# Two-layer hybrid decoder trunk: a new order of the first loads and of two scans, and the sum of the rotary parts moved from GpSimd to VectorE

**Profile.** One profiled execution on the slowest core, in us unless ns is written; L12 is line 12 of the kernel. 1 busy time (PEld: TensorE's weight loads), 2 busy tenths in 40 slices (PEclk: granted clock), 3 DMA queues, 4 the chain that ended last, 5 costly groups with the idle time before them and its releaser, 6 DMA issues.

```text
span 2082.8 us, 35305 instructions; the slowest of 8 cores (2070.5 to 2082.8 us)
## 1 busy us (share of the span) xinstructions
PE 1789.9 (86%) x12136; PEld 920.9 (44%) x12136; DVE 1019.5 (49%) x1726; ACT 844.8 (41%) x1398; POOL 302.6 (15%) x328
## 2 busy tenths in 40 slices
PE   1685888778999999987778888888877999999997
PEld 0232433333444444433555555555553344444443
DVE  0343443445445455455546656656646554444455
ACT  1554445654211111344555555455567421111133
POOL 1121111111000000001332232232231000000000
PEclk9998899999999999999999989999999999999999
DMA  8922242023253444222000020020020222120113
GB/s 182 190 41 41 42 73 50 1 41 61 46 93 65 76 89 81 41 41 41 2 2 1 1 42 1 2 42 1 2 42 1 41 41 41 31 51 3 39 41 121
DMA packets 20091, 96.15 MB, mean 46 GB/s; under 512 B 1472, under 2 KB 1856, under 8 KB 10704
## 3 DMA queue, kind: packets, MB, share of 16 engines
q0 software_dynamic: 10368, 75.50, 19.7%
q1 hardware_dynamic: 9552, 18.40, 2.7%
HBM read 161.01 MB, written 8.39 MB: 81 GB/s over the span
## 4 chain that ended last, share of the span: by engine, by line
PE 63%; DVE 9%; issue 8%; ACT 7%; POOL 6%; DMA 5%; DVEq 1%; ACTq 0%; POOLq 0%; SPq 0%
PE ps L586 21%; PE ps L595 20%; PE ps L638 3%; PE ps L649 3%; DMA xTs<-xT 3%; PE ps L798 2%; PE ps L734 2%; DMA wsl<-wblk 2%; PE ps L667 2%; PE ps L685 2%; POOL U L1456 2%; DVE U L1211 2%; POOL U L1447 1%; PE ps L577 1%; PE ps L714 1%
## 5 line engine op out<-in xcount | busy, mean ns | idle before, releaser
L595 PE MATMUL ps<-U,wsl 128*128 128x512 bf16 x2048 | 449.2, 379 | 10.9 <-DVE xTs L1125 10.9
L586 PE MATMUL ps<-hTs,wsl 128*128 128x512 bf16 x2048 | 454.2, 382 | 5.0 <-DVE U L1113 4.0
L896 ACT ACTIVATE U<-ps 128x512 f32<-128x512 f32 x256 | 151.8, 596 | 439.5 <-PE ps L586 428.9
L595 PEld LDWEIGHTS ps<-U,wsl 128*128 128x128 bf16 x2048 | 199.5, 98 | 255.4 <-issue 17.0
L586 PEld LDWEIGHTS ps<-hTs,wsl 128*128 128x128 bf16 x2048 | 200.0, 98 | 246.7 <-issue 12.7
L1113 DVE SCALAR_TENSOR_TENSOR U<-ps,U 128x512 bf16<-128x512 f32 x256 | 175.9, 691 | 262.0 <-ACT U L896 261.9
L917 ACT ACTIVATE U<-ps 128x1024 bf16<-128x1024 f32 (+1 forms) x288 | 264.8, 976 | 69.6 <-PE ps L615 56.8
L1125 DVE SCALAR_TENSOR_TENSOR xTs<-ps,modv,xTs 128x512 f32<-128x512 f32 x256 | 192.0, 750 | 202.2 <-PE ps L595 201.4
L638 PE MATMUL ps<-U 128*128 128x129 bf16 x2176 | 161.8, 227 | 51.6 <-DVE U L1211 51.5
L638 PEld LDWEIGHTS ps<-U 128*128 128x128 bf16 x2176 | 142.4, 102 | 83.8 <-issue 65.8
L856 ACT ACTIVATE U<-xTs 128x512 bf16<-128x512 f32 x132 | 80.5, 628 | 130.9 <-DVE xTs L1125 79.6
(11 more groups left out here) (121 smaller groups left out, 1880.6 us busy)
## 6 DMA issues: line engine op xcount, KB each, us to landing
wsl<-wblk POOLq DMA_DIRECT2D x60, 1024.0 KB, 11.9
U<-wblk POOLq DMA_DIRECT2D x12, 1024.0 KB, 8.0
xTs<-xT SPq DMA_DIRECT2D x4, 2048.0 KB, 27.5
outT<-xTs SPq DMA_DIRECT2D x3, 2048.0 KB, 7.0
outT<-xTs SPq DMA_DIRECT2D x4, 512.0 KB, 4.8
U<-pos SPq DMA_DIRECT2D x4, 256.0 KB, 10.5
U<-cst SPq DMA_DIRECT2D x1, 256.0 KB, 4.1
U<-rw SPq DMA_DIRECT2D x1, 128.0 KB, 16.6
```

The source lines that it names most:

```text
L586: m = pe.matmul(PS[b], w1[:, k * 1024 + j * 128:k * 1024 + (j + 1) * 128], hT[:, k, cols(tb)], start=(k == 0), stop=(k == 7))
L595: m = pe.matmul(PS[b], w2[:, j * 1024 + dch * 128:j * 1024 + (dch + 1) * 128], hidb[u % 2][:, j, :], start=(j == 0), stop=(j == 7))
L896: act.activation(msqb[j % 2], PS[b], AF.Square).then_inc(S["msq"].sem, S["msq"].up(l, u, j))
```

**Starting point.**

- median of 3 runs: 2085.2 us (2083.79 to 2085.99)
- the profiled execution: 2083.89 us, span of its slowest core 2082.8 us
- busy: TensorE, VectorE, ScalarE, GpSimd: 1789.9, 1019.5, 844.8, 302.6 us
- 0 to 90 us: TensorE busy, share of the DMA engines: 34.02 us, 0.94
- 280 to 600 us: TensorE, VectorE busy: 279.43, 151.17 us
- 1100 to 1250 us: TensorE, VectorE, GpSimd busy: 125.06, 86.35, 48.32 us
- four loads of a quarter of x, issue to landing, shortest / median / longest: 10.5 / 27.5 / 35.6 us
- sum of the rotation's parts, GpSimd, 128x512: 1280 ns each, 64 of them
- the same line's product of the sine, VectorE, 128x512: 689 ns each

**Task.**

```python
D_MODEL = 1024; BATCH = 8; SEQ = 2048; DEPTH = 2; D_FF = 4096
# layer 0: gated linear attention (4 heads), layer 1: differential attention (8 heads)
def reference(x, c, positions, ...):
    c_act = silu(c)
    for i in range(DEPTH):
        shift_t, scale_t, gate_t, shift_c, scale_c, gate_c = split(c_act @ ada_w[i] + ada_b[i], 6)
        h = rmsnorm(x, norm_g[i, 0]) * (1.0 + scale_t) + shift_t
        y = gla_mixer(h, ...) if i % 2 == 0 else diff_mixer(h, cos, sin, ...)
        x = x + gate_t * y
        h = rmsnorm(x, norm_g[i, 1]) * (1.0 + scale_c) + shift_c
        x = x + gate_c * (square(relu(h @ mlp_w1[i])) @ mlp_w2[i])
    return rmsnorm(x, final_g)

# gla_mixer: q, k, v, r, a = split(h @ w_in); log_a = log_sigmoid(a @ w_a2 + b_a) / 16
#   b = cumsum(log_a) within a chunk; q*exp(b), k*exp(-b); masked scores within the chunk,
#   a state carried from chunk to chunk; rmsnorm, times silu(r), @ w_o
# diff_mixer: q, k, v = split(h @ w_in); q, k = rope_partial(q), rope_partial(k)
#   a = softmax(q1 k1) - lam * softmax(q2 k2), causal; rmsnorm(a @ v), @ w_o
def rope_partial(x, cos, sin):
    x1, x2, rest = x[..., :half], x[..., half:ROPE_DIM], x[..., ROPE_DIM:]
    return concatenate([x1 * cos - x2 * sin, x2 * cos + x1 * sin, rest], axis=-1)
```

**Modification.** At the start the second half of the first block waits until the first quarter of x has landed; the third block waits for the whole second block; the second and the third quarter of x wait for the first and the second half of the third block. The squares of the first two quarters get a buffer each. In the linear attention VectorE's scan ("zs", the cumulative sum of the decay) leaves the item "z" and comes after the mask of the next chunk in the list. In the differential attention VectorE adds the rotation's two parts, directly after the product with the sine, and GpSimd's result operations ("E2") stand a slot later in the list.

```diff
@@ start_tiles
-    out += [("a", 0), ("z", 0, 0)]
-    fill = [("v", 0, 0), ("v", 0, 1), ("ze", 0, 0), ("z", 0, 1), ("v", 0, 2), ...
+    out += [("a", 0), ("z", 0, 0), ("zs", 0, 0)]
+    fill = [("v", 0, 0), ("v", 0, 1), ("ze", 0, 0), ("z", 0, 1), ("zs", 0, 1), ("v", 0, 2), ...
@@ gla_tiles
+            zs = [[("zs", n, 0)], [("zs", n, 1)]]
...
-        mid = early + [("CC", s, 1), ("OI", s, 0), f[0]] + z0 + [("CC", s, 2), ("OI", s, 1), f[1],
+        mid = early + [("CC", s, 1)] + zs[0] + [("OI", s, 0), f[0]] + z0 + [("CC", s, 2)] + zs[1] + [("OI", s, 1), f[1],
@@ att_tiles
             end = (h * PER_HEAD + STEPS.index((J, J))) // 2 + 1
+            put(end + 1, "E2", h, J)
             put(end + 1, "E3", h, J)
...
-    order = {"R": 0, "O": 1, "V": 2, "G": 4, "E4": 5, "E6": 6, "E3": 7, "E5": 8}
+    order = {"R": 0, "E2": 0.5, "O": 1, "V": 2, "G": 4, "E4": 5, "E6": 6, "E3": 7, "E5": 8}
...
-            tiles += av_tiles(av[0]) + items + av_tiles(av[1])
+            tiles += [e for e in items if e[0] == "E2"] + av_tiles(av[0])
+            tiles += [e for e in items if e[0] != "E2"] + av_tiles(av[1])
@@ av_tiles
-    return [("AV", st)] + ([("E1", h, J), ("E2", h, J)] if m == J else [])
+    return [("AV", st)] + ([("E1", h, J)] if m == J else [])
@@ two_squares
-    return nrm == 0 or (nrm == 1 and tb < 3)
+    return (nrm, tb) in ((0, 2), (0, 3), (1, 0), (1, 1), (1, 2))
@@ nsqb
+            if nrm == 0:
+                return Ub(4096 + 512 * k, 512)
@@ nsq_free
+            elif (nrm, tb) == (0, 1):
+                w.wait_ge(S["nsum"], S["nsum"].at(0, 0, k))
@@ by_pool
-            return two_squares(nrm, tb) and k % 2 == 0
+            return (nrm == 0 or two_squares(nrm, tb)) and k % 2 == 0
@@ act_program, project_vtok; the same in dve_program, scale_q
+                if s == 1:
+                    w.wait_ge(S["nsum"], S["nsum"].at(0, 1, 7))
@@ dve_program, rotate
                 dve.tensor_tensor(t2b, PS[b], Sb_[:, cols(tb)], ALU.mult).then_inc(
                     S["t2"].sem, S["t2"].up(h, isk, tb))
+                w.wait_ge(S["t2"], S["t2"].at(h, isk, tb))
+                if h >= 2:
+                    w.wait_ge(S["scm"], S["scm"].at((h - 1) * PER_HEAD - 1))
+                else:
+                    w.wait_ge(S["ymm"], S["ymm"].at(0, 14 + h, 7))
+                dst = kTb if isk else qTb
+                dve.tensor_tensor(dst[:, h % 2, cols(tb)], t1b, t2b, ALU.add).then_inc(
+                    S["qk"].sem, S["qk"].up(h, isk, tb))
@@ dve_program, the walk over the tiles
-                elif kind == "z":
+                elif kind == "zs":
                     decay_sums(*key)
@@ pool_program, load
                 if i == 2:
-                    w.wait_ge(S["d_w10"], 16)
+                    w.wait_ge(S["d_w11"], 16)
                 for half in range(2):
+                    if (i, half) == (0, 1):
+                        w.wait_ge(S["d_x0"], 16)
@@ pool_program
-            def rotated(h, isk, tb):
-                w.wait_ge(S["t2"], S["t2"].at(h, isk, tb))
...
-                pool.tensor_tensor(dst[:, h % 2, cols(tb)], t1b, t2b, ALU.add).then_inc(
-                    S["qk"].sem, S["qk"].up(h, isk, tb))
@@ sp_program
                 if tb == 1:
-                    w.wait_ge(S["d_w11"], 16)
+                    w.wait_ge(S["d_w20"], 16)
                 elif tb == 2:
                     w.wait_ge(S["d_w21"], 16)
```

More of the change, by code:

```diff
@@ L133, in start_tiles @@
     out += norm_tiles(0, 0, 8)
-    out += [("a", 0), ("z", 0, 0)]
-    fill = [("v", 0, 0), ("v", 0, 1), ("ze", 0, 0), ("z", 0, 1), ("v", 0, 2), ("q", 0, 0), ("k", 0, 0), ("v", 0, 3),
+    out += [("a", 0), ("z", 0, 0), ("zs", 0, 0)]
+    fill = [("v", 0, 0), ("v", 0, 1), ("ze", 0, 0), ("z", 0, 1), ("zs", 0, 1), ("v", 0, 2), ("q", 0, 0), ("k", 0, 0), ("v", 0, 3),
             ("ze", 0, 1), ("q", 0, 1), ("k", 0, 1)]
@@ L160, in gla_tiles @@
             z0 = z1 = []
+            zs = [[], []]
         late = {0: [("A", 0, 2, 0), ("A", 0, 2, 1), ("L", 5)],
@@ L1436, in gated @@
                     last.append(("og", (s, j4)))
-            def rotated(h, isk, tb):
-                w.wait_ge(S["t2"], S["t2"].at(h, isk, tb))
[L1440 to L1446, removed]
-                pool.tensor_tensor(dst[:, h % 2, cols(tb)], t1b, t2b, ALU.add).then_inc(
-                    S["qk"].sem, S["qk"].up(h, isk, tb))
-                last.append(("qk", (h, isk, tb)))
             def result_combined(h, J):
@@ L1475, in pool_program @@
                     gated(*key)
-                elif kind == "R":
-                    rotated(*key)
                 elif kind == "E2":
```

**Predicted.** The prediction took transfers to set the end of the start, and engine waits to count in both attentions. Its terms +11 - 7 + 2 = +6 us gave 2091 us, range 2070 to 2103 us.

**Outcome.** Change in run time: -0.79%.

| | before | after |
|---|---|---|
| median | 2085.6 us (2083.79 to 2087.57, 4 runs) | 2069.3 us (2068.63 to 2069.70, 4 runs) |
| span of the slowest core, profiled | 2082.8 us | 2067.6 us |
| mean granted TensorE clock, the two dies | 0.964, 0.962 | 0.967, 0.967 |

The kernel is faster by 16.3 us: ratio 0.9921, 95% interval 0.9904 to 0.9939. Forecast was 2091 us, slower.

What follows compares the result with a forecast made beforehand.

Steps and rivals of the forecast that it cites:

- +11 for the start: First loads: second quarter of x lands at 81 to 88 us, so the third quarter's sums come about 11 us later.
- -7 for linear attention: Linear attention: the mask no longer stands behind a scan waiting for ScalarE, which takes 7 us off.
- +2 for differential attention: Differential attention: VectorE no longer waits 15.5 us for GpSimd but makes 64 sums of 0.65 us; adds 2 us.
- what the scan in front of the mask costs: Linear attention: TensorE waited 17.6 us for the mask behind the scan; 7 us of gain was forecast.
- The strongest way to the other side: Start: second quarter of x lands near 60 us, start gains 5 us, kernel takes 2075 us; chance of faster overall 0.38.
- The later slot is worth nothing by itself: Differential attention: GpSimd's later result operations gain nothing alone, as GpSimd has hardly other work there.

**Why the prediction was wrong.**

The forecast was 2091 us: +11 for the start, -7 for linear attention, +2 for differential attention. Measured was 2069.3 us instead of 2085.6.

**The main cause of the measured outcome** is the scan. With the scan alone moved behind the mask the kernel before takes 2056.3 us, 29 less, and its linear attention 329.8 us instead of 360.4. The sum on VectorE brings another 9 us in differential attention, and the new order of the first loads takes about 21 back: with the loads as before and all else changed the kernel takes 2048.5 us.

**The step that failed: what the scan in front of the mask costs.** The prediction saw the mechanism, VectorE standing in front of a scan until ScalarE was ready while the scores of a finished chunk waited for their mask, and had the right wait before it, 17.6 us of TensorE. It took 7 us off where the run shows 27 to 30. Two things were missing. First, nearly all of that wait went away (4.0 us for the mask are left), and 6.1 us for the state, which follows the mask on VectorE, went the same way down to 2.3; the prediction took less than half of the one and nothing of the other. Second, such waits were followed by a lower granted clock: in the kernel before, eight 128x512 matmuls behind one took 2.68 us, and 1.89 at the same place after the change; the projections of q and k had a mean of 438 ns and then 379. On one core whose two traces hold every matmul, those of linear attention were busy 285.1 us before and 269.7 with the scan alone moved, at a mean granted clock of 0.91 and 0.95, while TensorE's idle time went from 81.0 to 62.5 us. So some 12 to 15 us of the gain go with the clock and 18 to 20 us with the waits; up to 5 of these are the wait for the third quarter of x, and 3.3 us came back in a longer start. The prediction had no term for the clock. The Trainium skill's page "TensorE: Matmul & The Clock Gate", Part 1, tells of two states, half clock and full clock, between which TensorE's recent activity decides; the trace agrees, with 128x128 matmuls of 0.31 and 0.22 us on the two sides of the change of clock.

**The start was right in direction and mechanism, and too small.** The prediction said that the second quarter of x, issued late and beside five halves of weights, would take 30 to 37 us and hold TensorE up until 81 to 88 us, and that the third quarter's sums would come 11 us later. The quarter took 37.91 us and TensorE went on at 94.28; the third quarter's sums came at 119.06 instead of 95.71 us, 23.4 later, and on the time the new order costs 20.8 us. It was issued at 54.9 us, not at 51, since the second block was there at 44 and a half of the third took 10.22 us. That sharing was the reason for the quarter's long transfer is shown by the run in which the third block waits for that quarter: it takes 10.31 us, and the kernel 2056.8, which wins back 8 to 16 of the 21 us. The packets fit the factor. From 60 to 88 us of the kernel after, the queues of the weights (q0) and of x (q1) moved (packets, MB, share of the DMA engines):

```profile
q0 software_dynamic: 576, 4.19, 86.1%
q1 hardware_dynamic: 568, 1.16, 16.0%
```

One packet of x goes for each packet of weights, and a packet of x is 2 KB where one of weights is 7 KB. So x gets a fifth of the bytes as long as weights are queued. The Trainium skill's page "DMA: Bandwidth & Descriptors", section "Queues, rings and completion order", states that a DMA engine takes turns between its queues packet by packet; by that rule, the trace agrees.

**Differential attention had the wrong sign.** The prediction set 64 more sums of the rotation's parts on VectorE against VectorE's wait of 15.5 us for GpSimd (in a part of the stage) and called it +2. With the sum alone moved, the stage got 9.6 us shorter, though a sum took 0.847 us there and not 0.65 as estimated. The prediction added up VectorE's work, on an engine that was busy 343 of 605 us. What the run shows is that TensorE's wait for VectorE's copy of a result went from 51.5 to 35.1 us while other waits grew by nearly as much, so that its idle time stayed at 102 us, and that its busy time fell from 505.5 to 495.5 us as the granted clock of the stage rose from 0.94 to 0.97. The clock was missing here as well; why it rose is not isolated. The Trainium skill's "GPSIMD Engine Reference", section 4.1, puts elementwise sums on VectorE, as GpSimd is about twice as slow with two inputs; the direction agrees, the size here is smaller: the same sum took 1.266 us on GpSimd and 0.847 on VectorE, a factor of 1.5.

**"The later slot is worth nothing by itself" holds only beside the other part.** With GpSimd's result operations a slot later and nothing else changed, the kernel takes 2079.5 us (ratio 0.9975, 0.9964 to 0.9985) and differential attention is 4 us shorter. Once the sum is on VectorE, nothing is left for it: the stage is 598 us with both and with the sum alone.

**The strongest way to the other side** was named as a quick second quarter of x, 2075 us. It came out on the other side, but not that way: the quarter was slower still than forecast.

**What to carry to other kernels.**

On an engine that works in order, look for an operation that waits for a far engine and ask what ready work stands behind it; moving it behind that work was worth 27 to 30 us here, where the wait for the mask was 17.6 us, because other waits stood behind it as well and because TensorE ran at its lower clock after such waits. When loads are put in order by urgency, look at who shares the engines with the next urgent one: here the queue with the small packets got a fifth of the bytes beside the queue with the large ones, so a 2 MB load took 38 us instead of 10. And when work moves to a busier engine, don't judge by the busy time that it adds, nor by one wait that it ends: compare TensorE's idle and busy time of the whole stage, for here the sum of the waits stayed the same and the gain was in the clock.

**What the runs showed of the hardware that was not expected.**

Waits of TensorE as short as 2.00 and 1.42 us, a few us apart, were followed by matmuls at the lower clock: in the kernel before the granted clock was 1.00 from 273.5 to 277.8 us, 0.50 from 278.1 to 281.0, 1.00 from 281.5 to 284.4 and 0.50 from 285.0 to 288.0. In differential attention the clock rose from 0.94 to 0.97 while TensorE's idle time stayed at 102 us. Weights alone and weights beside x moved at the same pace: 2.11 MB in the 14 us from 48 to 62 us of the kernel before, alone, and 4.19 MB in the 28 us from 60 to 88 us of the kernel after, with 1.16 MB of x beside them. GpSimd's sum of the two result parts, 128x256 in float32, took 0.738 us in the kernel before and 0.810 us with the rotation's sum on VectorE.
